# A decoder layer on eight cores: differential scores as pairs of 64-row matmuls, and bulk transfers cut and placed by TensorE's progress

**Profiler page.** How to read it: one execution, slowest core, us unless ns; L and a number is a source line. 1 busy time by engine, 2 the same in 40 slices (tenths; PEclk the granted TensorE clock), 3 DMA queues, 4 the chain that set the end, 5 groups by cost and what they waited for, 6 DMA issues and landing times.

```text
span 2815.2 us, 41321 instructions; the slowest of 8 cores (2786.8 to 2815.2 us)
## 1 busy us (share of the span) xinstructions
PE 2665.5 (95%) x15341; PEld 1347.8 (48%) x15642; DVE 1560.4 (55%) x3000; ACT 1150.7 (41%) x1974; POOL 625.5 (22%) x580
## 2 busy tenths in 40 slices
PE   4899997999898999999999999999999999999998
PEld 2344443444454555445555444454445545555443
DVE  2533227787657744574444778765845466334443
ACT  2411014343553464334654343354346524445221
POOL 1011137023124122401304206005013051040310
PEclk9999998999999999999999999999999999999999
DMA  9499768868969778595454564645654655335453
GB/s 192 97 175 169 138 131 261 190 184 238 215 169 253 196 193 214 177 242 166 159 188 142 198 194 159 217 147 184 213 165 142 206 173 177 133 126 199 157 183 123
DMA packets 144439, 505.66 MB, mean 180 GB/s; under 512 B 15392, under 2 KB 32160, under 8 KB 135840
## 3 DMA queue, kind: packets, MB, share of 16 engines
q1 hardware_dynamic: 132000, 441.85, 49.4%
q0 software_dynamic: 12240, 61.15, 15.1%
HBM read 484.87 MB, written 104.12 MB: 209 GB/s over the span
## 4 chain that ended last, share of the span: by engine, by line
PE 78%; DMA 11%; DVE 8%; issue 2%; SPq 1%; ACT 1%; POOL 0%; DVEq 0%; another core or an unknown queue 0%; POOLq 0%; ACTq 0%
PE psall L386 77%; DMA wf<-s_gu 3%; DMA wf<-w_gu 2%; DMA mt<-pos 2%; DMA wm<-s_in 1%; DVE nt L398 1%; DVE mt L398 1%; DVE bt L398 1%; DMA h<-xT 1%; DMA wm<-s_uq 1%; DVE junk L404 1%; SPq L420 1%; DMA wf<-w_dn 1%; DVE h L404 1%; DMA uF<-s_o 0%
## 5 line engine op out<-in xcount | busy, mean ns | idle before, releaser
L386 PE MATMUL psall<-uF,wf 128*128 128x512 bf16 x5997 | 1405.0, 383 | 55.6 <-DVE ft L404 14.3
L386 PEld LDWEIGHTS psall<-uF,wf 128*128 128x128 bf16 x6144 | 597.9, 99 | 733.3 <-issue 39.7
L392 ACT ACTIVATE pt<-psall 128x512 bf16<-128x512 f32 (+3 forms) x896 | 452.8, 559 | 407.8 <-PE psall L386 387.2
L386 PE MATMUL psall<-actv,wf 128*128 128x512 bf16 x2404 | 565.5, 381 | 7.8 <-DMA wf<-w_dn 4.4
L392 ACT ACTIVATE ft<-psall 128x512 f32<-128x512 f32 x352 | 209.8, 597 | 663.3 <-PE psall L386 651.6
L404 DVE SCALAR_TENSOR_TENSOR ft<-ft,psall 128x512 f32<-128x512 f32 x352 | 241.1, 685 | 316.4 <-ACT ft L392 314.9
L386 PEld LDWEIGHTS psall<-actv,wf 128*128 128x128 bf16 x2464 | 238.6, 98 | 269.2 <-issue 7.6
L404 DVE SCALAR_TENSOR_TENSOR h<-psall,SC,h 128x512 f32<-128x512 f32 x192 | 143.9, 750 | 371.4 <-PE psall L386 366.0
L398 DVE TENSOR_TENSOR actv<-ft,psall 128x512 bf16<-128x512 f32 x308 | 211.9, 688 | 191.5 <-PE psall L386 177.1
L398 POOL TENSOR_TENSOR sq<-h 128x512 f32<-128x512 f32 x182 | 206.4, 1134 | 317.8 <-DVE h L404 317.7
L386 PE MATMUL psall<-pastv,pt 128*128 128x129 bf16 x2304 | 224.3, 221 | 1.8
(11 more groups left out here) (108 smaller groups left out, 2034.1 us busy)
## 6 DMA issues: line engine op xcount, KB each, us to landing
wf<-s_gu SPq DMA_DIRECT2D x286, 512.0 KB, 5.1
wf<-s_dn SPq DMA_DIRECT2D x104, 512.0 KB, 4.3
wm<-s_in SPq DMA_DIRECT2D x72, 512.0 KB, 5.8
wf<-s_dn SPq DMA_DIRECT2D x52, 384.0 KB, 3.6
h<-xT SPq DMA_DIRECT2D x32, 512.0 KB, 15.7
s_h<-h SPq DMA_DIRECT2D x16, 1024.0 KB, 13.7
h<-s_h SPq DMA_DIRECT2D x32, 512.0 KB, 8.1
wf<-s_out SPq DMA_DIRECT2D x32, 512.0 KB, 4.2
```

The costliest lines, as they stand in the source:

```text
L386: return self.ride(self.eng.matmul(**kw))
L392: return self.ride(self.eng.activation(**kw))
```

**Timings so far.**

| | before |
|---|---|
| time, median of 3 runs | 2820.15 us (2803.89 to 2828.08) |
| the profiled execution's own time | 2816.92 us |
| its span, slowest of 8 cores | 2815.2 us (2786.8 to 2815.2 us) |
| TensorE matmul (PE) busy | 2665.5 us (95%) |
| weight load (PEld), VectorE, ScalarE, GpSimd busy | 48%, 55%, 41%, 22% |
| chain that ended last | PE 78%, DMA 11%, DVE 8% |

**Computes.**

```python
def causal_block_attention(q, k, v, scale, combine):
    # q, k: (B, S, H, M, Dk) with M softmax maps per head; v: (B, S, H, Dv)
    ...
        s = jnp.einsum('bqhmd,bkhmd->bhmqk', qb, kb,
                       preferred_element_type=jnp.float32) * scale
        s = jnp.where(causal, s, jnp.finfo(jnp.float32).min)
        p = jax.nn.softmax(s, axis=-1)
        w = combine(p).astype(v.dtype)
        outs.append(jnp.einsum('bhqk,bkhd->bqhd', w, vb))
...
    od = causal_block_attention(dq, dk, dv, DIFF_HEAD_DIM ** -0.5,
                                lambda p: p[:, :, 0] - lam * p[:, :, 1])
...
        h = h + 0.5 * g1 * swiglu(u, ffn1_w_gate[l], ffn1_w_up[l], ffn1_w_down[l])
        h = h + g2 * hybrid_mixer(u, ...)
        h = h + 0.5 * g3 * swiglu(u, ffn2_w_gate[l], ffn2_w_up[l], ffn2_w_down[l])
```

**Modification.** Differential scores: one step now covers two blocks of 128 keys. The queries of both maps stand in `qd` as the projection leaves them, map 0 on partitions 0 to 63 and map 1 on 64 to 127. Each step issues four matmuls of 64 rows and 256 columns, alternating between the partition halves and between two PSUM banks; two exponentials and eight `AV` matmuls follow. Scores are issued one such step ahead (three steps of one block before). The zero fill of `qz` goes. The other head group (`h >= 4`) keeps its form.

Transfers: the loads `x` and `unspill` and the store `spill` are queued as four pieces with places of their own in the plan, and each waits (`pace`) until TensorE has reached the matmul planned there; `su` waits so too. A write-back of a cast weight waits until that weight's first matmul group has finished. Two conversions of later weights move out of the lead phase, and some of the squares for norms move a little in the plan.

```diff
-    for h in range(8):
...
+    for h in range(4):
+        for c in range(2):
+            keys = [(True, j) for j in range(0, 2 * c + 2, 2)] + [(False, j) for j in range(0, npast, 2)]
             for x, (cur, j) in enumerate(keys):
...
-        put(228, "AV", t, h, c, x)
-        score(i + 3)
-        mask(i + 2)
+        while issued < len(st) and issued <= i + (1 if st[issued][0] < 4 else 3):
+            score(issued)
+            mask(issued)
+            issued += 1
+        put(456 if h < 4 else 228, "AV", t, h, c, x)
...
-    put(2.67, "spill", 0)
-    put(2.72, "x", 3)
+    for i in range(4):
+        put(2.68 + 0.02 * i, "spill", 0, i)
+        put(2.78 + 0.03 * i, "x", 3, i)
...
-                put(x + 1.25, "unspill", after[1])
+                for i in range(4):
+                    put(x + 1.25 + 0.06 * i, "unspill", after[1], i)
...
-        qz = sb("qz", [128, 4, 2, 2, 256], BF16)
+        qd = sb("qd", [128, 4, 512], BF16)
...
+            elif k == "S" and u[2] < 4:
+                bank[u] = (3, 4, 7)[nm % 3], (3, 4, 7)[(nm + 1) % 3]
+                nm += 2
...
+        progress = [(at[u], S["gate_mm" if u[0] == "gate" else "down_part"], N[u] + 1) for u in plan if u[0] == "gate" or (u[0] == "dn" and u[4] == 2)]
...
-                    mm = pe.matmul(out=PS[b][:, 0:2 * n].rearrange("p (m n) -> p m n", m=2), lhsT=keys, rhs=qz[:, h, c, :, q0 * 128:256], start=True, stop=True)
+                    for kb in range(2):
+                        keys = kst[:, h, (j + kb) * 128:(j + kb + 1) * 128] if cur else pastK[h % 2][:, (j + kb) * 128:(j + kb + 1) * 128]
+                        a = q0 * kb * 128
+                        for b, rows in zip(bank[u], (LO, HI)):
+                            mm = pe.matmul(out=PS[b][:, kb * 256:(kb + 1) * 256 - a], lhsT=keys[rows, :], rhs=qd[rows, h, c * 256 + a:(c + 1) * 256],
+                                           start=True, stop=True)
...
+                for m in range(2 if h < 4 else 1):
+                    if e + m >= 6:
+                        act.wait_ge(S["av_mm"], N["AV", *steps_by_exp[e + m - 6]] + 1)
+                    n = 512 - q0 * 128
+                    act.activation(out=pt[(e + m) % 6][:, 0:n], in_=PS[bank[u][m] if h < 4 else bank[u]][:, 0:n], func=AF.Exp,
+                                   scale=0.125 if h < 4 else 96.0 ** -0.5).then_inc(S["exp"], 1)
...
+            def pace(sp, x):
+                place, sem, count = max(p for p in progress if p[0] <= x)
+                sp.wait_ge(sem, count)
...
             elif k == "wf save" ...
                 sp.wait_ge(*landed_of[ring][i])
+                sp.wait_ge(*finished(first_reader_of[ring][i]))
                 sp.dma_start(out=scr[:, 0:cols], in_=ring_of[ring][i % n][:, 0:cols]).then_inc(S[ring + "_out"][i % n], 16)
```

More of the change, by code:

```diff
@@ L53, in steps @@
     out = []
-    for h in range(8):
[L55 to L59, removed]
-            for x, (cur, j) in enumerate(keys):
-                r = (j - 2 * c if diff else j) if cur else -1
-                out.append((h, c, x, cur, j, max(r, 0), r >= 0, x == len(keys) - 1, nq))
+    for h in range(4):
+        for c in range(2):
+            keys = [(True, j) for j in range(0, 2 * c + 2, 2)] + [(False, j) for j in range(0, npast, 2)]
+            for x, (cur, j) in enumerate(keys):
+                diag = cur and j == 2 * c
+                out.append((h, c, x, cur, j, 1 if diag else 0, diag, x == len(keys) - 1, 2))
+    for h in range(4, 8):
+        keys = [(True, j) for j in range(4)] + [(False, j) for j in range(npast)]
+        for x, (cur, j) in enumerate(keys):
+            out.append((h, 0, x, cur, j, j if cur else 0, cur, x == len(keys) - 1, 4))
     return out
@@ L123, in mask @@
             put(0, "mask", t, *st[i][:3])
[L125 to L128, removed]
+    issued = 0
     for i, s in enumerate(st):
         h, c, x = s[:3]
-        put(228, "AV", t, h, c, x)
-        score(i + 3)
-        mask(i + 2)
+        while issued < len(st) and issued <= i + (1 if st[issued][0] < 4 else 3):
[3 more added lines that the diff above has]
+        put(456 if h < 4 else 228, "AV", t, h, c, x)
         if s[7]:
@@ L161, in make_plan @@
     put(-1.99, "cact")
-    put(-2.0, "x", 0)
+    for i in range(4):
+        put(-2.0, "x", 0, i)
     for j in (4, 5, 6, 7):
@@ L180, in make_plan @@
         if t != LEAD[0] and f == 0:
-            put(x - 0.2, "x", t)
+            for i in range(4):
+                put(x - 0.2, "x", t, i)
             a = x - (0.001 if t == LEAD[1] else 0.07)
@@ L195, in make_plan @@
                 put(x, "derive", j // 4)
-        if t == LEAD[-1] and f >= 3 and f % 2:
+        if t == LEAD[-1] and 3 <= f < 19 and f % 2:
             put(x, "conv", conv, ("up", 1, t, f))
@@ L226, in make_plan @@
         put(2.94 + 0.004 * k, "ap", "N2", 1, k)
-    put(2.84, "spill", 1)
-    put(2.98, "su", 1)
+    for i in range(4):
+        put(3.03 + 0.03 * i, "spill", 1, i)
+    put(3.01, "su", 1)
     for k in range(NK):
@@ L239, in make_plan @@
         put(3.13 + 0.012 * k, "ap", "N2", 2, k)
-    put(3.01, "spill", 2)
-    put(3.24, "su", 2)
-    put(3.05, "x", 4)
+    for i in range(4):
+        put(3.15 + 0.03 * i, "spill", 2, i)
+        put(3.29 + 0.03 * i, "x", 4, i)
+    put(3.27, "su", 2)
     for n, (f, t) in enumerate(ORDER):
@@ L269, in make_plan @@
                 put(x + 1.07 + 0.012 * k, "ap", "N2", t, k)
-            put(x + 1.04, "spill", t)
+            for i in range(4):
+                put(x + 1.03 + 0.04 * i, "spill", t, i)
             put(x + 1.19, "su", t)
@@ L291, in make_plan @@
             if after[0] == 1:
-                put(x + 1.25, "x", after[1])
-            else:
-                put(x + 1.25, "unspill", after[1])
+                for i in range(4):
+                    put(x + 1.23 + 0.04 * i, "x", after[1], i)
+            else:
+                for i in range(4):
+                    put(x + 1.25 + 0.06 * i, "unspill", after[1], i)
         if nxt is not None and nxt[0] == 1:
             for k in range(NK):
-                put(x + 0.35 + 0.02 * k, "sq", "N1", nxt[1], k)
+                put(x + 0.37 + 0.03 * k, "sq", "N1", nxt[1], k)
             put(x + GU + 0.002, "st", "N1", nxt[1])
@@ L462, in matmul @@
         n = math.prod(out.shape[1:])
-        return self.step(25.0 if n < 16 else 425.0 if rhs.dtype == F32R else max(57.0, 0.42 * n + 1.0))
+        rows = 0.5 if lhsT.shape[0] == 64 else 1.0
+        return self.step(25.0 if n < 16 else 425.0 if rhs.dtype == F32R else max(57.0, rows * (0.42 * n + 1.0)))
     def transpose(self, **kw):
@@ L751, in build @@
         step_of = {(t, s[0], s[1], s[2]): s for t in range(NT) for s in steps(t)}
+        exps, masks = {}, {}
+        steps_by_exp = []
+        for u in plan:
+            if u[0] == "S":
+                exps[u[1:]] = len(steps_by_exp)
+                steps_by_exp += [u[1:]] * (2 if u[2] < 4 else 1)
+        n = 0
+        for u in plan:
+            if u[0] == "mask":
+                masks[u[1:]] = n
+                n += 2 if u[2] < 4 else 1
         def finished(u):
@@ L928, in build @@
         landed_of = {"wf": wf_landed, "wm": wm_landed}
+        first_reader_of = {"wf": {i: u for u, i in wf_first.items()}, "wm": {i: u for u, i in wm_first.items()}}
         last_reader = {"wf": {i: u for u, i in wf_last.items()}, "wm": {i: u for u, i in wm_last.items()}}
@@ L1147, in tensor_part @@
                 else:
-                    keys = pastK[h % 2][:, j * 128:(j + 1) * 128]
                     pe.wait_ge(S["k_in"][h % 2], 16 * (N["past", t, h] // 2 + 1))
                 if h < 4:
-                    mm = pe.matmul(out=PS[b][:, 0:2 * n].rearrange("p (m n) -> p m n", m=2), lhsT=keys, rhs=qz[:, h, c, :, q0 * 128:256], start=True, stop=True)
-                else:
+                    for b in bank[u]:
+                        bank_free(b)
+                    for kb in range(2):
[4 more added lines that the diff above has]
+                                           start=True, stop=True)
+                    emptied[bank[u][0]] = (S["exp"], e + 1)
+                    emptied[bank[u][1]] = (S["exp"], e + 2)
+                else:
+                    b = bank[u]
+                    n = (nq - q0) * 128
+                    bank_free(b)
+                    keys = kst[:, h, j * 128:(j + 1) * 128] if cur else pastK[h % 2][:, j * 128:(j + 1) * 128]
                     mm = pe.matmul(out=PS[b][:, 0:n], lhsT=keys, rhs=qm[:, h - 4, q0 * 128:512], start=True, stop=True)
+                    emptied[b] = (S["exp"], e + 1)
                 mm.then_inc(S["score_mm"], 1)
-                emptied[b] = (S["exp"], N[u] + 1)
             elif k == "AV":
@@ L1159, in tensor_part @@
                 _, _, _, cur, j, q0, diag, ends, nq = step_of[t, h, c, x]
-                g = N["S", t, h, c, x]
-                p = pt[g % 6]
+                e = exps[u[1:]]
+                maps = 2 if h < 4 else 1
                 if x == 0:
```

(78 more changed lines are left out.)

17 lines of the change are left out of this document (4 added, 13 removed).

**After the run.** Run time went up by 0.74%.

The change made the kernel slightly slower: 1.0074 times the time of before, 95% interval 1.0043 to 1.0105, from 22 runs of each. The medians are 2848.49 us and 2826.94 us; they count disturbed executions too, which the ratio leaves out. The profiled execution of the changed kernel took 2822.45 us, its slowest core 2820.3 us.

A forecast was written before the change was run, and what follows sets the result against it. The prediction took TensorE, its matmuls busy 95% of the span, to bound the kernel. Its terms summed to 60 - 45 - 5 + 25 = 35 us gained, giving 2785 us, range 2730 to 2840 us.

The forecast's parts named there:

- Half the time for the scores, worth 60 us: Differential score matmuls on TensorE: 64-row matmuls side by side on both array halves halve about 120 us, gaining 60 us.
- Half of 0.16 us is lost at each of 576 changes, 45 us: TensorE switching between 128-row and 64-row matmuls: half the 0.16 us overlap of score matmuls lost each time, about 45 us.
- Pieces placed by progress and later write-backs gain 25 us: Transfers: paced pieces and later write-backs remove most TensorE waits on weights and a little lead phase, gaining 25 us.
- One step ahead adds 5 us of waits on exponentials: Differential scores issued one step ahead with three banks instead of three steps: some added waits on exponentials, priced at 5 us.
- The strongest way to the other side: Full 0.16 us lost at 576 changes, 92 us against 60 us, paced transfers delaying weights: 2850 us; slower by over 1%: 0.20.

**Why the prediction was wrong.**

The forecast was 2785 us, 1.2% faster; measured was 0.74% slower (0.43% to 1.05%). The main cause: the matmuls of 64 rows save 56 us of columns per core and lose 57 us at the places where TensorE goes from 128 to 64 rows and back, so that nothing is left to pay for two costs. The new order of the scores, alone, makes the kernel 12 us slower (0.42%), and the residual's transfers in paced pieces, alone, make it 10 us slower (0.34%), where the forecast had 25 us gained from the transfers. That gain with the wrong sign is the largest of the misses.

- "Half the time for the scores, worth 60 us." Right in mechanism and size: the columns fell from 2651.7 us to 2595.4 us per core, and the two halves start 3 ns apart. The Trainium skill (TensorE: Matmul & The Clock Gate, Part 3 on packing small matmuls) says that matmuls on different row groups run concurrently, starting within about 4 ns; the trace agrees.
- "Half of 0.16 us is lost at each of 576 changes, 45 us." The mechanism was right, the size a little small: 56.8 us, 0.10 us at each change. The Trainium skill (TensorEngine Tiling (Array Packing), Key Properties) says that a change of the tiling mode drains TensorE; the trace agrees that time is lost there, and shows besides that the weights of the next matmul are no longer loaded beside the one before. Which of the two makes the 0.10 us was not separated. With four matmuls of 128 rows of zero-padded queries in the same steps the kernel took 1.0059 times the time of before (1.0046 to 1.0072), and with 64 rows priced like 128 in the plan 1.0040 (1.0022 to 1.0058): by these two, 64 rows bring some 5 us, which is not clear of noise.
- "Pieces placed by progress and later write-backs gain 25 us." This is the step that failed, in its sign. TensorE's waits on the weights read back from the scratch for feed-forward and mixer (`s_gu`, `s_in`) did shrink, from 25.0 us to 9.6 us on the slowest cores. But the forecast looked at these waits alone. SyncE's one queue carries the residual's pieces, the weights, the token positions and the store of the values, and the new places moved four pieces of `x` from 448 us to between 504 and 518 us (one core), right ahead of the positions and that store. With the paced pieces alone SyncE spent 24.5 us issuing the store (14.0 us before), VectorE waited 39.9 us for the positions (21.1 us), TensorE lost 9 us of a lead of 13 us over the kernel before between 540 and 560 us (means of four cores), where it waits for VectorE behind the positions, and the kernel took 1.0034 times the time of before (1.0018 to 1.0049), 10 us. The late write-backs alone made 1.0010 (1.0000 to 1.0021).
- "One step ahead adds 5 us of waits on exponentials." Too small, and the wait was another. The new scores alone took 1.0042 times the time of before (1.0024 to 1.0061), 12 us, with 0.8 us net from the matmuls themselves. With the positions loaded a tile ahead the same kernel came to 1.0013 (0.9998 to 1.0029), so most of those 12 us may hang on VectorE's wait for the positions. VectorE didn't wait longer in sum (22.4 us against 21.1 us), but at other places: between 1200 and 1300 us it waited 4.2 to 10.3 us on the eight cores (at most 2.4 us before), and TensorE's pauses there grew from 5.3 us to 8.4 us, 6.5 us with the early positions (means of six cores). What the early positions would give the kernel before was not tried, so the cause of this cost stays open.
- The low clock was missing from the sum. In a pause of 6.9 us, for one, TensorE's granted clock fell to 1.2 GHz and stayed there for the eight matmuls behind it, which took 3.57 us instead of 1.89 us; in its profiled execution the changed kernel lost 34.4 us per core to the low clock, 25.5 us before. In eight of the fourteen timed runs behind its ratio some of its cores had a mean clock of 0.973 to 0.979, against 0.984 to 0.988 in the profiled one. What lowers it there no trace shows, and no run that counts in the ratios of the experiments has such a core; some of the 0.74% may therefore not be the change's.
- The strongest way to the other side, all changes at the full 0.16 us and paced transfers ahead of weights in SyncE's queue, named both mechanisms at work. It put 0.16 us on each change of form, which costs 0.10 us. That its 2850 us lies near the measured median is luck: the new order of the scores and the low clock, which it left out, make up for that.

With the positions loaded ahead in the changed kernel it still took 1.0050 times the time of before (1.0030 to 1.0069): with VectorE's wait gone, TensorE waited up to 9.2 us for weights that stood behind the store of the values, whose issue held SyncE for 19.84 us. That points to the queue, and not to one wait in it, as the cost of the pieces; it is argued from traces, not shown by a run. It is not settled how much of it remains inside the full change either: without the pieces but with the rest the kernel took 1.0066 (1.0040 to 1.0093), though VectorE's wait for the positions fell from 34.8 us to 22.6 us.

**What to carry to other kernels.**

Matmuls of 64 rows between others of 128 rows have to pay for the change of form: here a stay of two pairs of 256 columns saves 0.22 us and loses 0.20 us at its two ends, so count the changes of form before counting the saved columns. When bulk transfers are moved away from one wait, look at what stands behind them in the same queue at the new place; here it was a small load that VectorE waits for (the positions). Loading it a tile ahead took its wait from 22 us to 2 us, and the time from 1.0042 to 1.0013 where the transfers stood as before; beside the paced pieces the kernel stayed at 1.0050. A pause of TensorE can cost more than its length, when the clock falls in it and stays low behind it.

**What the runs showed of the hardware.**

- The issue of one transfer can hold its queue for long: the store of the values took 0.37 us to issue at one place (957.93 us, one core of the changed kernel) and 19.84 us at another (720.25 us, one core of the changed kernel with the early positions).
- Two 64-row matmuls of 256 columns on the two halves of the array start 3 ns apart and the next pair 0.12 us later; entering and leaving this form costs 0.10 us each.
- With the paced pieces alone TensorE's mean clock on one core was 0.94 over 120 us with a pause of 11.89 us, and 0.99 over the same stretch of the kernel before, with a pause of 3.84 us there.
